# Two first-layer transfers in flight at a time, and three constant transfers folded into one

### Which function is being tuned?

```python
for l in range(DEPTH):
    m = split(silu(cond) @ w_ada[l] + b_ada[l], 6)          # shift, scale, gate, twice
    h = rms_norm(x, g1[l]) * (1 + m[1]) + m[0]
    q, k, v = split(h @ w_qkv[l], 3)                        # q and k RMS-normed per head
    q, k = rope_2d(q), rope_2d(k)                           # even l, latent tokens
    o = diff_attend(q, k, v)  or  na_attend(q, k, v)
    x = x + m[2] * (o @ w_o[l])
    h = rms_norm(x, g2[l]) * (1 + m[4]) + m[3]
    x = x + m[5] * (relu(h @ w1[l]) ** 2 @ w2[l])
```

### What was edited?

The rule for layer 0's loads becomes: load 2 is issued after the first half of x has landed, load 3 after load 1, load 4 after load 2; the rotary tables after load 3, the second half of x after load 4, load 5 after the tables, load 6 after the second half of x, load 7 after load 5. GpSimd itself waits for each landing. The identity and the rotation matrix are appended to the constants' tensor and come, in float32, into a buffer that is not used yet (one transfer on the SyncE queue); VectorE casts them, and widens the flag, in three instructions.

```diff
--- before.py
+++ after.py
@@ -300,6 +300,7 @@
             slab_buf[key], slab_before[key] = b, in_buf[b][-1]
             in_buf[b].append(key)
         slab_load[key] = len(in_buf[slab_buf[key]])
+    loads = [it[1:] for it in order if it[0] == "ld"]
     ring_a = {it: n for n, it in enumerate(i for i in order if i[0] in ("qk", "v"))}
     ring_a_items = sorted(ring_a, key=lambda k: ring_a[k])
     a_layer = [48 * l for l in range(DEPTH)]
@@ -341,7 +342,6 @@
 
     ada_before = {it: count("ada", it) for it in order if it[0] in ("modd", "qk", "qn", "v", "de")}
     ot_before = {it: sum(1 for k in order[:at[it]] if k[0] == "de" and k[3] == 3) for it in order if it[0] == "adh"}
-    CONST_POOL = 16 * 3
 
     def din(name, shape):
         return nc.dram_tensor(name, list(shape), F32, kind="ExternalInput").ap()
@@ -350,7 +350,7 @@
         return nc.dram_tensor(name, list(shape), F32, kind="ExternalOutput").ap()
 
     x_d = din("xT", (128, 8, NT))
-    cst_d = din("cst", (128, 287))
+    cst_d = din("cst", (128, 543))
     ck_d = din("ckT", (DEPTH, 128, 8, L_CTX))
     cv_d = din("cv", (DEPTH, 2, 128, D))
     w_ada_d = din("w_ada", (DEPTH, 12, 128, 4096))
@@ -359,9 +359,6 @@
     w_o_d = din("w_o", (DEPTH, 2, 128, 4096))
     w_fc1_d = din("w_fc1", (DEPTH, 8, 128, 4096))
     w_fc2_d = din("w_fc2", (DEPTH, 8, 128, 4096))
-    ident_d = din("ident", (128, 128))
-    rrope_d = din("rropeT", (128, 128))
-    flag_d = din("flag", (128, 96))
     cos_d = din("cosT", (128, NT))
     sin_d = din("sinT", (128, NT))
     bias_d = din("bias", (2, 16, 128, 1792))
@@ -422,6 +419,7 @@
         cst = sb("cst_sb", (128, 287), F32)
         condT, badaT, gnorm = cst[:, 0:8], cst[:, 8:200], cst[:, 200:264]
         qkg, subg, lamv, flag = cst[:, 264:276], cst[:, 276:278], cst[0:64, 278:286], cst[:, 286:287]
+        identf, rropef = PT32[4][:, 0:128], PT32[4][:, 128:256]
         scb = sb("scb", (128, 8), BF16)
         qg8 = sb("qg8", (128, 2), F32)
         subg2 = sb("subg2_sb", (128, 2), F32)
@@ -439,7 +437,7 @@
         ess = [sb("ess%d" % i, (128, 8), F32) for i in range(2)]
         ps = es.enter_context(nc.psum_tensor("ps", [128, 4096], F32))
 
-        const_sp, const_pool, ones_set, scb_ok, small_ok = sem("const_sp"), sem("const_pool"), sem("ones_set"), sem("scb_ok"), sem("small_ok")
+        const_sp, const_bf, const_rr, ones_set, scb_ok, small_ok = sem("const_sp"), sem("const_bf"), sem("const_rr"), sem("ones_set"), sem("scb_ok"), sem("small_ok")
         x_ld = [sem("x_ld0"), sem("x_ld1")]
         slab_ld = [sem("slab_ld%d" % i) for i in range(NS)]
         ada_mm, ada_ok, modv_ok = sem("ada_mm"), sem("ada_ok"), sem("modv_ok")
@@ -504,7 +502,8 @@
 
         @block.sync
         def sync_program(e):
-            e.dma_start(out=cst[:], in_=cst_d).then_inc(const_sp, 16)
+            e.dma_start(out=cst[:], in_=cst_d[:, 0:287]).then_inc(const_sp, 16)
+            e.dma_start(out=PT32[4][:, 0:256], in_=cst_d[:, 287:543]).then_inc(const_rr, 16)
             for it in order:
                 kind, n = it[0], nth[it]
                 if kind == "tab":
@@ -565,28 +564,42 @@
                     e.wait_ge(f2_mm, f2_n(it[1], it[2], 1) + 1)
 
             src_of = {"ada": w_ada_d, "qk": w_qk_d, "v": w_v_d, "o": w_o_d, "f1": w_fc1_d, "f2": w_fc2_d}
+
+            def landed(k):
+
+                key = loads[k]
+                e.wait_ge(slab_ld[slab_buf[key]], 16 * slab_load[key])
+
             for it in order:
                 kind, n = it[0], nth[it]
                 if kind == "ld":
                     slab_free(it[1:])
                     if n == 1:
                         e.dma_start(out=xT[:, :, half(0)], in_=x_d[:, :, half(0)]).then_inc(x_ld[0], 16)
+                    if n == 2:
+                        e.wait_ge(x_ld[0], 16)
+                    if n in (3, 4):
+                        landed(n - 2)
                     if n == 5:
+                        landed(3)
                         e.dma_start(out=tab[0], in_=cos_d).then_inc(tab_first, 16)
                         e.dma_start(out=tab[1], in_=sin_d).then_inc(tab_first, 16)
+                        landed(4)
                         e.dma_start(out=xT[:, :, half(1)], in_=x_d[:, :, half(1)]).then_inc(x_ld[1], 16)
+                    if n == 5:
+                        e.wait_ge(tab_first, 32)
+                    if n == 6:
+                        e.wait_ge(x_ld[1], 16)
+                    if n == 7:
+                        landed(5)
                     b = slab_buf[it[1:]]
                     e.dma_start(out=slabs[b][:], in_=src_of[it[1]][it[2], it[3]]).then_inc(slab_ld[b], 16)
-                    if n == 2:
-                        e.dma_start(out=rropeb[:], in_=rrope_d).then_inc(const_pool, 16)
-                        e.dma_start(out=identb[:], in_=ident_d).then_inc(const_pool, 16)
-                        e.dma_start(out=flagb[:], in_=flag_d).then_inc(const_pool, 16)
                 elif kind == "ones":
                     l = it[1]
                     if l >= 1:
                         e.wait_ge(f2_mm, 16 * l)
                     else:
-                        e.wait_ge(const_pool, CONST_POOL)
+                        e.wait_ge(const_bf, 3)
                         e.wait_ge(n_mm, 16)
                     e.dma_start(out=ckT[:], in_=ck_d[l]).then_inc(att_ld, 16)
                     if is_na(l):
@@ -1065,6 +1078,10 @@
             e.memset(bonesb[64:128, 64:128], 1.0).then_inc(ones_set, 1)
             e.memset(bonesb[0:64, 64:128], 0.0).then_inc(ones_set, 1)
             e.memset(bonesb[64:128, 0:64], 0.0).then_inc(ones_set, 1)
+            e.wait_ge(const_rr, 16)
+            e.tensor_copy(out=rropeb[:], in_=rropef).then_inc(const_bf, 1)
+            e.tensor_copy(out=identb[:], in_=identf).then_inc(const_bf, 1)
+            e.tensor_copy(out=flagb[:], in_=flag.to_broadcast([128, 96])).then_inc(const_bf, 1)
             for i in range(2):
                 for j in range(2):
                     e.tensor_tensor(out=lamp[:, 2 * i + j:2 * i + j + 1], in0=lamv[:, 4 * i + 2 * j:4 * i + 2 * j + 1],
...
-        m["cst"] = f(np.concatenate([col_t(cond, 8), badaT, gnorm, qkg, subg, lamv, m["flag"][:, 0:1]], axis=1))
+        m["cst"] = f(np.concatenate([col_t(cond, 8), badaT, gnorm, qkg, subg, lamv,
+                                      np.full((128, 1), 1.0 if core < 4 else 0.0), ident, rr], axis=1))
```

More of the change, by code:

```diff
@@ L1384 @@
         "w_fc2": f(np.stack([slabs_of(w_fc2[l], 8) for l in range(DEPTH)])),
-        "ident": ident, "rropeT": rr,
     }
@@ L1388 @@
     cos_s, sin_s = _rope_tables(tokens)
-    latent = {"flag": np.ones((128, 96), np.float32), "cosT": cos_s, "sinT": sin_s,
+    latent = {"cosT": cos_s, "sinT": sin_s,
               "bias": _bias_tables(np.asarray(rel_bias_na, np.float32))}
-    prompt = {"flag": np.zeros((128, 96), np.float32), "cosT": np.ones((128, NT), np.float32),
+    prompt = {"cosT": np.ones((128, NT), np.float32),
               "sinT": np.zeros((128, NT), np.float32), "bias": _prompt_bias(),
```

### What did one profiled run look like?

The page is one execution under the profiler, slowest core; times in us unless marked ns, Lnnn a source line. Parts: engine busy times, 40 slices in busy tenths (PEclk is TensorE's granted clock), DMA queues, the critical chain, the costliest instruction groups (busy, mean ns, idle before and its releaser), DMA issues.

```text
span 1994.2 us, 36918 instructions; the slowest of 8 cores (1977.7 to 1994.2 us)
## 1 busy us (share of the span) xinstructions
PE 1870.7 (94%) x13308; PEld 941.7 (47%) x13308; DVE 969.6 (49%) x1541; ACT 1092.4 (55%) x1612; POOL 316.5 (16%) x425
## 2 busy tenths in 40 slices
PE   1798999999999989999999999999999998899999
PEld 1244666444444455444444466644444444544444
DVE  0685555733124388533248655574322537864311
ACT  2678998632027797531148789964310768863200
POOL 1453111000005400000025411100000350000000
PEclk9899999999999999999999999999999998999999
DMA  9688655276338871484455675544834687325351
GB/s 182 139 164 168 109 107 106 44 127 127 66 69 163 187 227 58 81 145 92 85 92 130 172 132 99 99 81 85 148 66 83 119 182 210 110 43 98 77 121 43
DMA packets 61449, 231.20 MB, mean 116 GB/s; under 512 B 18144, under 2 KB 18272, under 8 KB 42848
## 3 DMA queue, kind: packets, MB, share of 16 engines
q0 software_dynamic: 35504, 160.53, 46.4%
q1 hardware_dynamic: 25776, 68.32, 10.0%
HBM read 346.36 MB, written 37.75 MB: 193 GB/s over the span
## 4 chain that ended last, share of the span: by engine, by line
PE 72%; ACT 11%; DMA 8%; issue 6%; DVE 3%; POOL 0%; ACTq 0%; DVEq 0%; SPq 0%; POOLq 0%
PE ps L936 22%; PE ps L922 22%; ACT work L1022 7%; PE ps L728 6%; PE ps L910 6%; PE ps L791 5%; PE ps L735 3%; PE ps L773 2%; DMA nk<-work 2%; DMA nv<-vst 2%; DMA slab<-w_qk 2%; PE ps L696 1%; DMA slab<-w_ada 1%; PE ps L878 1%; ACT work L1040 1%
## 5 line engine op out<-in xcount | busy, mean ns | idle before, releaser
L922 PE MATMUL ps<-hT,slab 128*128 128x512 bf16 x2048 | 446.5, 379 | 2.8 <-ACT hT L980 2.8
L936 PE MATMUL ps<-work,slab 128*128 128x512 bf16 x2048 | 443.2, 379 | 0.0
L1022 ACT ACTIVATE work<-ps 128x1024 bf16<-128x1024 f32 x320 | 305.3, 1023 | 24.9 <-PE ps L773 24.7
L936 PEld LDWEIGHTS ps<-work,slab 128*128 128x128 bf16 x2048 | 200.4, 98 | 241.6
L922 PEld LDWEIGHTS ps<-hT,slab 128*128 128x128 bf16 x2048 | 199.5, 98 | 242.5 <-issue 4.6
L728 PE MATMUL ps<-hT,slab 128*128 128x512 bf16 x1024 | 246.5, 384 | 15.9 <-DMA slab<-w_qk 9.7
L791 PE MATMUL ps<-work 128*128 128x129 bf16 x2560 | 202.9, 221 | 4.5 <-issue 3.5
L1258 DVE SCALAR_TENSOR_TENSOR xT_sb<-ps,modT,xT_sb 128x512 f32<-128x512 f32 x64 | 48.0, 751 | 304.0 <-PE ps L936 304.0
L791 PEld LDWEIGHTS ps<-work 128*128 128x128 bf16 x2560 | 146.7, 97 | 76.5 <-issue 69.4
L969 ACT ACTIVATE sqs<-xT_sb 128x512 bf16<-128x512 f32 x70 | 43.4, 628 | 239.8 <-DVE xT_sb L1258 226.0
L728 PEld LDWEIGHTS ps<-hT,slab 128*128 128x128 bf16 x1024 | 100.0, 98 | 139.2 <-issue 24.6
(11 more groups left out here) (139 smaller groups left out, 2154.5 us busy)
## 6 DMA issues: line engine op xcount, KB each, us to landing
slab<-w_fc POOLq DMA_DIRECT2D x64, 1024.0 KB, 8.9
slab<-w_ada POOLq DMA_DIRECT2D x48, 1024.0 KB, 9.8
slab<-w_qk POOLq DMA_DIRECT2D x16, 1024.0 KB, 10.3
nk<-work SPq DMA_DIRECT2D x64, 256.0 KB, 4.5
nv<-vst SPq DMA_DIRECT2D x56, 256.0 KB, 5.2
tabs<-bias SPq DMA_DIRECT2D x16, 896.0 KB, 7.4
hT<-bias SPq DMA_DIRECT2D x16, 896.0 KB, 6.2
slab<-w_v POOLq DMA_DIRECT2D x8, 1024.0 KB, 9.7
```

Source lines behind the costliest of these rows:

```text
L922: ins = e.matmul(bank(n % 4), slab(it)[:, kc * 512 + (f % 4) * 128:kc * 512 + (f % 4) * 128 + 128], h3[:, kc, half(hf)], start=kc == 0, st ...
L936: ins = e.matmul(bank(g % 4), slab(it)[:, kc * 128:(kc + 1) * 128], h1T[:, kc, half(hf)], start=kc == 0, stop=kc == 31)
L1022: e.activation(out=PT[(n % 160 + 4) % 6], in_=ps[:, 1024 * (n % 2):1024 * (n % 2) + 1024], func=AF.Exp, scale=0.125)._wait_ge(sd_mm, n + 1 ...
```

### What were the times without the change?

| | us |
|---|---|
| median of three executions | 2078.81 |
| the three executions | 1991.58, 2078.81, 2304.04 |
| profiled execution, span of its slowest core (3) | 1994.2 |
| same execution, spans of the eight cores | 1977.7 to 1994.2 |
| TensorE busy | 1870.7 (94%) |
| ScalarE busy | 1092.4 (55%) |
| VectorE busy | 969.6 (49%) |
| GpSimd's DMA queue, share of 16 engines | 46.4% |

### What was expected?

The prediction took transfers to bound the first 71 us, with the path through the wait for the second w_qk slab. From 1991.6 us, 9 us gained less 1 to 2 for gaps gave 1984 us, range 1970 to 2001.

### What happened to the run time?

The kernel now needs 0.58% more time.

The changed kernel is slower: its median is 2006.37 us (five executions, 1995.1 to 2213.34) against 1992.68 us for the kernel before (five executions in all); the ratio is 1.0058 with a 95% interval of 1.0036 to 1.008. Executions in which the cores of one die show a lower granted clock than those of the other, as in the one of 2213.34 us (0.85 to 0.87 against 0.99), are left out of every ratio. The difference is clear of the noise and under 1%. The profiled execution took 1997.87 us, with a span of 1996.3 us on its slowest core, again core 3; before it was 1994.2 us.

A forecast was written before the change was run, and what follows sets the result against it.

The forecast's parts named there:

- the gain that was forecast: First 71 us: 9 us gained, 1 to 2 taken off for gaps after landings, expected to arrive at the end.
- The fourth w_ada slab lands at 39 us, not 45: Modulation loads: two in flight, 6.6 MB at 182 GB/s are 36 us, plus 3 us of start.
- the 1 to 2 us set aside for them: Deduction from the 9 us gain for gaps after each landing, where one transfer is left alone in flight.
- The projection then starts near 44: First projection, behind the norm: starts near 44 us instead of 50.26, its first block ending at 55.
- the 6 us: First projection: its forecast move from a start at 50.26 us to one near 44.
- Load 5 lands near 62, since only 10.7 MB lie ahead of it or beside it, at 182 GB/s: Second w_qk slab: 59 us and the start, near 62 where 70.6 was measured; a stall of about 7 us remains.
- The V slab is in time: V projection: its slab, issued near 62 us, lands near 72; needed 16.4 us after the stall's end.
- The constants end off the path: Small constants: cost three issues of 0.5 us; VectorE's casts are hidden before the first slab.
- GpSimd stands behind the landings with its squares: GpSimd's queue during the loads: part of the opposing case, with a start 8 us longer and 2000 us.
- the case for slower: Loads: two in flight leave the queue unfilled, nearly 8.9 us per serial slab, start 8 us longer: 2000 us; chance slower 0.03.

### Why was the prediction wrong?

It forecast 1984 us, 8 us faster; the changed kernel was slower by 0.58% (interval 0.36 to 0.8%), and by 0.17% (0.02 to 0.32%) when it was timed again. The main cause of the slowdown is a collision of GpSimd and VectorE that the new wait ahead of load 7, the third w_qk slab, sets up. GpSimd's eight squares of x, which ran while TensorE and VectorE were idle, move behind the end of TensorE's stall, its wait for load 5 (the second w_qk slab). There VectorE's first add of two SBUF tiles takes 4.46 us, not 0.69. With the squares moved ahead of that wait and nothing else changed, the ratio to the kernel before was 0.9993; with that one wait added to the kernel before, it was 1.0025. So two steps failed: the gain that was forecast did not come, for the change without the collision is worth nothing that can be measured; and the collision, which the prediction had put at nothing, made a loss of it.

- *The fourth w_ada slab lands at 39 us, not 45.* The direction held, the size did not: in core 3 it landed at 42.5. The sum took 6.6 MB; 6.96 MB had moved by then, for it counted a slab of 1024 KB as 1 MB, and in the unit of its 182 GB/s a slab is 1.05 MB. With its own 182 GB/s and 3 us of start, 6.96 MB give 41.2 us. The last 1.3 us go to gaps: where one lands and the next is only then issued, the engines run short (DMA share 0.77 from 24 to 29 us, where it was 0.99). That is within the 1 to 2 us set aside for them.
- *The projection then starts near 44.* This failed. The norm in front of it took 5.2 us in the kernel before, so a slab used at 42.78 allows 47.9. But the projection also needs the first w_qk slab, whose load now waits for the third w_ada slab: issued at 35.59, not at 14.47, it was there only at 49.2, and in core 3 the projection started at 49.40 after 5.63 us of waiting for it. In three of the eight cores this slab came last, in the other five the norm. The prediction saw the wait for the shift and scale and left out the one that ended next to it. Of the 6 us, 0.9 arrived in core 3, and 0.7 in the median of the cores (48.5 against 49.1).
- *Load 5 lands near 62, since only 10.7 MB lie ahead of it or beside it, at 182 GB/s.* This failed, and with it the gain. It landed at 72.7 in core 3, and up to then 12.79 MB had moved. At 182 GB/s and with 3 us of start these give 73.3 us, so the term that was mis-sized is the bytes. The 2.1 MB that it lacked are the unit of the slabs and halves (0.5), the rest of the second half of x (0.3), half of the next V slab (0.56), and K's stores and the constants (0.7). Against the kernel before, which had moved 13.36 MB when load 5 was there at 70.6 us, only 0.57 MB fewer moved, and at a lower rate: 176 GB/s over these 72.7 us against 189, with an almost empty stretch at 50 to 53 us (48 GB/s), in which load 5 waited to be issued. So the stall ended at 72.96, not earlier than the 70.86 of before; over the eight cores the median is 70.6 against 70.5. The waits changed the order of landing, hardly the sum of what must land. The Trainium skill, page "DMA: Bandwidth & Descriptors", section "Specifications", gives about 1 us to the first byte for a transfer issued by GpSimd. The 50 to 53 us stretch agrees in kind, and is longer, since the load behind it was held as well.
- *The V slab is in time.* Right, though later than forecast: issued at 64.92, it landed 15.0 us later, at 80 and not near 72, and the V projection never waited for it.
- *The constants end off the path.* Right: packed and cast on VectorE, with no wait added, they gave 0.9994.
- *GpSimd stands behind the landings with its squares.* It was named as part of the case for slower, but priced as a longer start. What was missing is what the squares collide with: the price is 4.46 - 0.69 = 3.8 us on VectorE, in a chain that TensorE waits for. The stretch from the second projection's first product to the sum of squares grew from 13.1 to 13.9 us to 17.1 on all eight cores. In core 3 it grew by 3.95 us; of that, TensorE's lower clock right after the stall can have made 0.18, as the VectorE chain starts 4.73 us behind that product, where it was 4.55.

The V projection starts 4.9 us later in the median of the cores, which is 0.25% of the time. The experiments on the wait agree with it: 1.0025 with the wait alone, and 1.0017 for the changed kernel against 0.9993 with its squares moved, a difference of 0.24%.

The 4.9 us are more than the 3.8 of the add, and some of the rest is TensorE's clock, behind the collision. TensorE idles 3.0 to 3.2 us before the eight products of the sum of squares (2.5 to 2.9 in the kernel before), and they took 3.3 to 3.4 us in every core of the changed kernel. In the kernel before they took 1.7 us in four cores and 2.2 to 3.3 in the other four. Core 2 is one of the four; its granted clock over these products (the third number from the end, behind the busy times of the engines) is 1.00 before, in the first line, and 0.50 (1.2 GHz) in the changed kernel, in the second:

```profile
85.00:86.80 1.80, 1.71 (x8) 0.87 (x9) 1.64 (x3) 0.51 (x1) 0.06 (x1) 1.00 0.39 146
```

```profile
86.80:90.20 3.40, 3.36 (x8) 1.27 (x9) 1.60 (x3) 0.46 (x1) 0.61 (x1) 0.50 0.41 154
```

The first comparison shows 0.58%, and what its excess is stays open: two of its four executions had a pair of cores at a granted clock of 0.973 to 0.977. When the two kernels were timed again, none of the eleven of the changed kernel had such a pair and one of the thirty of the kernel before had (2009.66 us), so nothing ties this to the change.

### What carries over to other kernels?

A wait put into an engine's queue for the sake of a transfer delays everything behind it in that queue; if the wait ends with the same event that ends the stall, all that used to fill the stall is pushed onto the busy time after it. So list what stands behind the new wait, and look at what the other engines do then: GpSimd reading SBUF against VectorE with two SBUF inputs is the pair that met here. It costs nothing where no other engine waits for VectorE: with the squares ahead of the wait, one core still had an add of 8.15 us, inside TensorE's stall, and lost nothing by it. And before counting on throttled loads, add up what must land before each use, with every load that the next work needs, in the same unit as the rate.

### What did the runs show of the hardware?

VectorE's add was held for a whole row of GpSimd instructions, not for one: four squares of 1.0 us were left when it started, and it took 4.46 us; with eight more squares ahead, twelve were left and it took 12.43; in one core of the kernel with the squares moved ahead of the wait, the first of eight had just begun and it took 8.15. The squares kept their 1.0 us each. The Trainium skill, page "SBUF — State Buffer", section "SBUF: two separate sides", says that the shared pair of ports is held for the whole instruction and that the other engine fully blocks; the runs agree that it blocks, and show it for up to twelve instructions in a row. Held for one square alone the add would have taken at most 0.69 + 1.0 = 1.7 us, by an estimate from these lengths.
